# Reordering VectorE and ScalarE ahead of TensorE's products in a hybrid backbone step

## The edit

It moves work inside the three stages and splits three signals in two; no arithmetic, no transfer and no buffer is added or removed.

- Scan: ScalarE takes `erow` in turn 0, ahead of the HGRN2 copies. VectorE takes `la` to `ula` of the next unit (now `gates_of`) at the end of the unit, ahead of the `hattn` collection, and the three `gd` steps ahead of the subtraction; kT is scaled ahead of qT. L1838 waits for E1 as well; L1855 waits for the first `DT` in place of the third (the third is asked for at the output product); L1864 waits for the subtraction of its own direction (`rd`) in place of the whole `res`, which is asked for later.
- RWKV scan: `sm` is taken before the last level's copies into `invT`. Y signals once per direction, and `arb` waits for its own direction.
- Merge: the root of tile m is taken in turn A of tile m + 2, after the first copy; for the last two tiles it stays where it was.

```diff
@@ merge, scalar
+                def root(m):
+                    act.wait_ge(s_var, m + 1)
+                    act.activation(mv[:, 3:4], mv[:, 2:3], ACT.Sqrt).then_inc(s_std, 1)
...
                         n_t += 1
+                        if kind == "A" and m >= 2 and q == 0:
+                            root(m - 2)
...
-                    if kind == "B":
-                        act.wait_ge(s_var, m + 1)
-                        act.activation(mv[:, 3:4], mv[:, 2:3], ACT.Sqrt).then_inc(s_std, 1)
+                    if kind == "B" and m + 2 >= TILES:
+                        root(m)
@@ scan, tensor
                     pe.wait_ge(s.gl, u + 1)
+                    pe.wait_ge(s.E1, u + 1)
...
                     pe.wait_ge(s.A, 2 * u + 2)
-                    pe.wait_ge(s.DT, 3 * u + 3)
+                    pe.wait_ge(s.DT, 3 * u + 1)
...
                             if v == 1:
-                                pe.wait_ge(s.res, u + 1)
+                                pe.wait_ge(s.rd, 2 * u + d + 1)
...
+                    pe.wait_ge(s.res, u + 1)
                     for d in range(2):
                         pe.wait_ge(sd[d].xt, 7 * u + 7)
...
+                    pe.wait_ge(s.DT, 3 * u + 3)
                     for d in range(2):
                         pe.wait_ge(s.vnc, 2 * u + d + 1)
@@ scan, scalar
-                    yield
                     act.wait_ge(s.G, u + 1)
                     if u:
                         act.wait_ge(s_gout, 32 * u)
                     act.activation(erow[:], heads(ps[:, XB:XB + 2, :]), ACT.Exp).then_inc(s.er, 1)
+                    yield
@@ scan, vector
+                    if u == 0:
+                        gates_of(0)
                     dve.wait_ge(s.gsum, u + 1)
                     dve.tensor_copy(g[:], ps[:, YB, 0:8]).then_inc(s.gcopy, 1)
+                    dve.wait_ge(s.er, u + 1)
+                    step(dve.tensor_copy(gd[:, 0, 0:4], ps[:, XB, P - 1:CHUNK:P]))
...
+                    dve.wait_ge(s.er, u + 1)
+                    dve.tensor_tensor(kT[:], kT[:], erow[:], ALU.mult).then_inc(s.DT, 1)
                     dve.tensor_tensor(qT[:], qT[:], erow[:], ALU.mult).then_inc(s.DT, 1)
-                    dve.tensor_tensor(kT[:], kT[:], erow[:], ALU.mult).then_inc(s.DT, 1)
...
+                        dve.tensor_tensor(of_dir(res, d), x[:, d, 1024:1536].rearrange("p (h t) -> p h t", h=4),
+                                          bank(XB + d), ALU.subtract).then_inc(s.rd, 1)
...
+                    if u + 1 < TILES:
+                        gates_of(u + 1)
                     yield
@@ RWKV scan, tensor
-                    t.then_inc(s.Y, 1)
+                        if p % 4 == 3:
+                            t.then_inc(s.Y, 1)
@@ RWKV scan, vector
-                        if k == 2 and u:
-                            dve.wait_ge(s.Y, u)
                         for d in range(2):
+                            if k == 2 and u:
+                                dve.wait_ge(s.Y, 2 * u + d - 1)
                             dve.wait_ge(made, 2 * u + d + 1)
...
+                        if v == LEVELS - 1:
+                            S = state(u)
...
+                            dve.wait_ge(s.ex, 5 * u + 5)
+                            dve.tensor_tensor(sm[:], S[:], wide(emid[:, u % 2]), ALU.mult).then_inc(s.sm, 1)
                         for d in range(2):
                             dve.wait_ge(sd[d].D, HIGH * u + q + 1)
```

More of the change, by code:

```diff
@@ L1728, in scan_stage @@
         s = named(**{n: st.sem("g" + n) for n in
-                     "t tc gsum ula G gcopy kk E1 E2 er D gl egl A DT ks res vn vnc o oc kdec st fin".split()})
+                     "t tc gsum rd ula G gcopy kk E1 E2 er D gl egl A DT ks res vn vnc o oc kdec st fin".split()})
         sd = [named(**{n: st.sem(f"g{n}{d}") for n in "x xt T W wc D".split()}) for d in range(2)]
@@ L2106, in _, with gates_of @@
                 step = Chain(dve, s_dve)
-                def gdn(u):
-                    S, x = state(gstate, u), gx[:, u % 2]
+                def gates_of(u):
+                    x = gx[:, u % 2]
                     dve.wait_ge(s_gx[u % 2], 32 * (u // 2 + 1))
@@ L2116, in gdn @@
                     dve.tensor_tensor(four(ula[:]), per_dir(cum[:]), four(wide(la[:])), ALU.mult).then_inc(s.ula, 1)
-                    yield
+                def gdn(u):
+                    S, x = state(gstate, u), gx[:, u % 2]
+                    if u == 0:
+                        gates_of(0)
                     dve.wait_ge(s.gsum, u + 1)
                     dve.tensor_copy(g[:], ps[:, YB, 0:8]).then_inc(s.gcopy, 1)
+                    dve.wait_ge(s.er, u + 1)
+                    step(dve.tensor_copy(gd[:, 0, 0:4], ps[:, XB, P - 1:CHUNK:P]))
+                    step(dve.tensor_copy(gd[:, 0, 4:8], ps[:, XB + 1, 0:CHUNK:P]))
                     dve.wait_ge(s.gcopy, u + 1)
-                    dve.wait_ge(s.er, u + 1)
+                    dve.tensor_tensor(gd[:, 1, :], gd[:, 0, :], g[:], ALU.subtract).then_inc(s.gl, 1)
                     step(dve.tensor_tensor(ediff[:], heads(ps[:, XB:XB + 2, :]), wide(g[:]), ALU.subtract))
@@ L2124, in gdn @@
                     dve.tensor_scalar(decT[:], ediff[:], 0.0, None, ALU.min).then_inc(s.E2, 1)
-                    step(dve.tensor_copy(gd[:, 0, 0:4], ps[:, XB, P - 1:CHUNK:P]))
-                    step(dve.tensor_copy(gd[:, 0, 4:8], ps[:, XB + 1, 0:CHUNK:P]))
-                    dve.tensor_tensor(gd[:, 1, :], gd[:, 0, :], g[:], ALU.subtract).then_inc(s.gl, 1)
+                    yield
                     yield
@@ L2149, in gdn @@
                     for d in range(2):
-                        step(dve.tensor_tensor(of_dir(res, d), x[:, d, 1024:1536].rearrange("p (h t) -> p h t", h=4),
-                                               bank(XB + d), ALU.subtract))
+                        dve.tensor_tensor(of_dir(res, d), x[:, d, 1024:1536].rearrange("p (h t) -> p h t", h=4),
+                                          bank(XB + d), ALU.subtract).then_inc(s.rd, 1)
+                    dve.wait_ge(s.rd, 2 * u + 2)
                     dve.tensor_tensor(res[:], res[:], wide(be[:]), ALU.mult).then_inc(s.res, 1)
@@ L2768, in back @@
                     yield
-                    act.wait_ge(s.Y, u + 1)
+                    act.wait_ge(s.Y, 2 * u + 2)
                     act.copy(o[:], two(TB)).then_inc(s.oc, 1)
@@ L2811, in front @@
                         if b == 0 and u >= 2:
-                            dve.wait_ge(s.Y, u - 1)
+                            dve.wait_ge(s.Y, 2 * u - 2)
                         if b == 1 and u:
@@ L2862, in solve @@
                         yield
+                        if v == LEVELS - 1:
+                            S = state(u)
+                            if u == 1:
+                                dve.wait_ge(s.state, 32)
+                            if u:
+                                dve.wait_ge(s.fin, 2 * u)
+                                dve.wait_ge(s.Y, 2 * u)
+                            dve.wait_ge(s.ex, 5 * u + 5)
+                            dve.tensor_tensor(sm[:], S[:], wide(emid[:, u % 2]), ALU.mult).then_inc(s.sm, 1)
                         for d in range(2):
@@ L2870, in solve @@
                         if v == LEVELS - 1:
[L2871 to L2878, removed]
+                            dve.wait_ge(s.sm, u + 1)
                             dve.wait_ge(s.efin, u + 1)
```

## The computation

```python
def gdn_chunk_scan(q, k, v, log_a, beta, s0):                      # mixer A, per direction and head
    g = jnp.cumsum(log_a...)                                       # inside a chunk
    decay = jnp.exp(jnp.where(incl, g[..., :, None] - g[..., None, :], -jnp.inf))
    a_mat = jnp.where(strict, beta * (k @ k.T) * decay, 0.0)
    sol = triangular_solve(eye + a_mat, [beta * v, beta * exp(g) * k])   # u, w
    attn = (q @ k.T) * decay
    def step(S, ...):
        v_new = u_c - w_c @ S
        o = (q * exp(g)) @ S + attn_c @ v_new
        S = S * exp(g_last) + k_dec.T @ v_new

def rwkv_scan(r, dec, k, v, kk, a, s0, reverse):                   # mixer D, token by token
    sa = S @ -kk_t
    S = S * w_t + outer(sa, kk_t * a_t) + outer(v_t, k_t);  y_t = S @ r_t

gates = jax.nn.sigmoid(P['merge'])                                 # the merge
out = jnp.sum(gates * einsum('blmc,mcd->blmd', branches, w_branch), axis=2) @ w_out
x = layer_norm(alpha * x + g1 * out, ln1_g, ln1_b)
```

## The kernel as it stood

| | us |
|---|---|
| median of 3 runs (8656.19 to 8670.41) | 8662.72 |
| the profiled execution, its own time | 8671.73 |
| its span, first to last instruction | 8669.7 |
| scan, RWKV scan, merge in layer 0, stretches of the trace | 508, 472, 295 |

### Profiler output for the unedited kernel

One profiled execution on the slowest core, in us unless ns is written; L12 is line 12 of the kernel. 1 busy time (PEld: TensorE's weight loads), 2 busy tenths in 40 slices (PEclk: granted clock), 3 DMA queues, 4 the chain that ended last, 5 costly groups with the idle time before them and its releaser, 6 DMA issues. The chain is left out here.

```text
span 8669.7 us, 83035 instructions
## 1 busy us (share of the span) xinstructions
PE 6922.0 (80%) x30058; PEld 4519.0 (52%) x30058; DVE 5164.9 (60%) x8622; ACT 1683.2 (19%) x3369; POOL 2817.1 (32%) x2734
## 2 busy tenths in 40 slices
PE   7989878798874777777779898787988757777776
PEld 5875768788352222222268667687974522222222
DVE  5532766643547677777555327666535487676774
ACT  1012233211211111111110223332111111111111
POOL 0000002100205777777700000121002067777775
PEclk9989989887987999999989899898879879999999
DMA  4334531121428999999933346311223399999998
GB/s 157 126 115 144 211 137 40 51 59 47 177 79 340 409 410 408 407 402 400 399 119 116 128 138 218 122 40 53 59 100 122 112 367 409 410 407 407 403 400 355
DMA packets 736188, 1952.33 MB, mean 225 GB/s; under 512 B 136137, under 2 KB 260873, under 8 KB 731787
## 3 DMA queue, kind: packets, MB, share of 16 engines
q0 software_dynamic: 368640, 1342.34, 39.1%
q1 hardware_dynamic: 367154, 604.87, 19.9%
HBM read 1807.28 MB, written 145.99 MB: 225 GB/s over the span
## 5 line engine op out<-in xcount | busy, mean ns | idle before, releaser
L713 PE MATMUL expert_acc<-expert_row,expert_diag 128*128 128x512 f32 x4992 | 2435.5, 617 | 897.4 <-DMA expert_row<-in_peer_v,expert_idx 579.0
L713 PEld LDWEIGHTS expert_acc<-expert_row,expert_diag 128*128 128x128 f32 x4992 | 874.5, 192 | 2435.6 <-issue 1332.5
L832 DVE CUSTOM_DVE_ANT_0 expert_junk<-expert_row,expert_h 128x1024 f32<-128x1024 f32 x1280 | 1554.2, 1221 | 908.2 <-DMA expert_row<-in_peer_u,expert_idx 855.7
L676 POOL DMA_INDIRECT expert_row<-in_peer_u,expert_idx x1280 | 1214.8, 949 | 993.5 <-DVE expert_idx L800 559.6
L676 POOL DMA_INDIRECT expert_row<-in_peer_v,expert_idx x1280 | 1226.7, 958 | 496.0 <-issue 297.3
L2090 POOL TENSOR_TENSOR scan_kl<-scan_hkT,scan_ex 128x1024 f32<-128x1024 f32 x70 | 178.9, 2555 | 3094.3 <-ACT scan_ex L2055 3094.3
L745 ACT ACTIVATE expert_diag<-expert_ident,expert_wt 128x128 f32<-128x128 f32 x1248 | 464.0, 397 | 1640.5 <-PE expert_acc L713 1507.6
L381 PE MATMUL proj_ps<-proj_wl,proj_hT 128*128 128x512 f32 (+1 forms) x1600 | 633.6, 396 | 83.3 <-issue 69.5
L381 PE MATMUL proj_ps<-proj_wh,proj_hT 128*128 128x512 f32 (+1 forms) x1600 | 630.6, 394 | 0.0
L381 PE MATMUL proj_ps<-proj_wh,proj_hTl 128*128 128x512 f32 (+1 forms) x1600 | 630.0, 394 | 0.0
L381 PEld LDWEIGHTS proj_ps<-proj_wl,proj_hT 128*128 128x128 f32 x1600 | 305.2, 191 | 155.2 <-issue 86.4
(11 more groups left out here) (466 smaller groups left out, 10545.0 us busy)
## 6 DMA issues: line engine op xcount, KB each, us to landing
proj_w<-in_w_in SPq DMA_DIRECT2D x30, 2048.0 KB, 9.8
na_modw<-in_w_mod_late SPq DMA_DIRECT2D x48, 1024.0 KB, 5.3
mcols_w<-in_w_in SPq DMA_DIRECT2D x32, 1024.0 KB, 6.4
scratch_PR<-proj_o SPq DMA_DIRECT2D x30, 1024.0 KB, 5.3
rprep_xs<-scratch_PR SPq DMA_DIRECT2D x30, 928.0 KB, 12.8
gprep_xs<-scratch_PR SPq DMA_DIRECT2D x30, 768.0 KB, 10.0
scratch_RQ<-rprep_res SPq DMA_DIRECT2D x10, 2304.0 KB, 7.1
rw_x<-scratch_RQ SPq DMA_DIRECT2D x40, 512.0 KB
```

The lines of the kernel that those rows point to most:

```text
L676: pool.indirect_dma_start(out=slot(kind, n), out_offset=None, in_=e.peer_u if kind == "dot" else e.peer_v, in_offset=bass.IndirectOffsetOn ...
L713: mm = pe.matmul(acc[:, i % 2, c, :], diag[:, done % DIAGS, :], slot("sum", n)[:, c * CHUNK:(c + 1) * CHUNK], start=(k == 0), stop=(k == P ...
L832: dve.tensor_tensor_reduce(junk[:, n % 2], slot("dot", n), flat(h[:]), 1.0, 0.0, ALU.mult, ALU.add, hid[:, k:k + 1]).then_inc(s.dot, 1)
```

## Timing with the edit

Change in run time: -1.4%.

The changed kernel takes 8541.52 us (median of 4 runs, 8534.37 to 8546.14); the kernel before, beside it, 8663.19. The ratio is 0.9859 (95% interval 0.9842 to 0.9876): 122 us less, where 153 were forecast. The range held it; the gain is a fifth smaller than forecast. Its profiled execution took 8545.97, with a span of 8544.1.

What follows compares the result with a forecast made beforehand. TensorE was taken to set the time nearly everywhere, with gains only where it idles or runs at its lower clock. Scan 54, RWKV scan 67 and merge 32 sum to 153 off 8662.7, giving 8510 us, range 8482 to 8560.

Steps and rivals of the forecast that it cites:

- `erow` early: Scan: `erow` in turn 0 starts 4.0 us earlier, bringing `a` 3.9 earlier in each of 10 units.
- kT first: Scan: L1855 asks for kT only, so two VectorE steps, 2.26 us, leave its path in each of 10 units.
- The term for the 8 boundaries: Scan: moved gates remove L1821's 1.79 wait but lengthen L1964's to 3.2; lower clock costs 1.0 each, 8 us lost.
- R at 1.00: RWKV scan: early `sm` removes R's 1.97 us wait, and R runs at Y's rate, 5.5 us instead of 10.4.
- B's wait: RWKV scan: TensorE newly waits some 2.3 us for `aak`, which stands behind `base`; B then runs at the lower rate.
- C's wait: RWKV scan: Y's signal per direction cuts C's wait from 1.38 to about 0.4; with C's faster rate, 2.2 us counted.
- Y starts at 1804.25 instead of 1808.74, 4.5: RWKV scan: after the new wait and B at the lower rate, Y still starts 4.5 us earlier per unit.
- without the new wait before B: RWKV scan, high case: if TensorE does not wait for `aak` before B, the stage gains up to 78 us.
- The third rival: Slower: new waits before L1964 (10 places) and B (8) put the clock down lastingly; 8735 us, chance 0.03.
- The first rival: RWKV scan: R stays at the lower clock, so the gain is 123 and the time 8540 us; chance 0.15.
- The wait: Merge: the root leaves the copies' way, so six waits of 4.20 us become 0.67, gaining 21.
- The level: Merge: the first 16 products behind each of six waits leave the lower clock, 1.8 us each, 10.8 in all.

Runs made afterwards that it cites:

- the kernels above: Changed and follow-up kernels with the same stage code; mean scan 482 against 505 us before, RWKV scan 444 against 465, merge 275 to 278 against 293 to 295.
- gates at the old place: Changed kernel with VectorE's steps la to ula back at the head of the next unit: 8504.93 us, ratio 0.9808.
- the kernel with the gates behind `hattn`: Changed kernel with VectorE's steps la to ula right behind the collection into `hattn` instead of ahead of it: 8508.12 us, ratio 0.9827.
- the RWKV part alone: Kernel before with only the RWKV scan's part of the diff: 8629.45 us against 8667.97, ratio 0.9954.
- the three kernels without the wait: Changed kernel with `aak` masked inside `base` (8480.87 us); that plus gates behind `hattn` (8462.1); the latter with the state product waiting for all DT (8494.27).

## Review

### Why the prediction was right, and where it was off

| term | forecast | the changed kernel's profile | mean over the kernels above |
|---|---|---|---|
| scan | 54 | 56 | 2 × 23 = 46 |
| RWKV scan | 67 | 38 | 2 × 21 = 42 |
| merge | 32 | 36 | 2 × 17.6 = 35 |

The means add up to 123, the gain of 122 within 1 us. The forecast of 153 was 8 too large in the scan and 25 in the RWKV scan, and 3 too small in the merge. The time lies inside the forecast's range.

**Scan.** The path was as worked out: `erow` early gives VectorE 4 us, kT first 2.26, and L1861 comes 6.3 earlier in nine units and 4.9 in one, 62 as forecast. (Two readings were more even than the rows: 20.6 holds in eight units, the first of each layer has 23.4 and 22.0; the wait before L1855 is 1.70 to 3.94, not near 3.31 in all 10.) The term for the 8 boundaries was too small: the forecast took 1.0 for each, 8 in all, and gates as changed against gates at the old place is 482 against 469, 25 in both layers. About 12 of these are at the boundary itself, 1.64 of longer wait and 1.6 because the level behind it is down for 3.4 us, less the 1.79 that goes. The rest is more time at the lower level in the units behind; the kernel with the gates behind `hattn` has such stretches too, without the wait of 3.11, so their cause stays open. What the forecast did not count makes the loss good in part: before, 6.8 us of lower level stood near the waits of L1838 and L1855 in nine of ten heads (3.4 in the other); now 3.4 us stand there in three heads and none in seven. Two terms were off, with opposite sign, and that the sum came out near is in part luck.

**RWKV scan, the step that failed.** The first half was right: R at 1.00 in 5.45 (5.5 forecast), B's wait 2.35 (2.3), B at the lower level, 3.78 (3.4), C's wait 0.30 (0.4). A unit in which the level was back by Y took 71.2 in place of 78.4, 7.2 for the 6.7 forecast. The step that failed is "Y starts at 1804.25 instead of 1808.74, 4.5", with Y at its old 9.15: the forecast put the lower level at B only. It lasts from 3.4 to 27 us behind the same wait of 2.3, and where it covers Y it costs 8 us (17.3 for 9.1), more than the 4.5. It covered Y in three of the eight units of the changed kernel, and in three in the RWKV part alone (81.2, 81.5, and 77.9 in a unit before the last, which takes 69 otherwise). In the three kernels without the wait units take 65.0 to 70.9, and the RWKV scan gains 2 × (465 − 414) = 102 in all, more than the 78 that the forecast gave for "without the new wait before B".

The third rival named this mechanism, as a case that would reverse the sign: it happened at B in three of eight units and cost some 3 × 8 = 25 us, not 225. (It counted the wait before L1964 at 10 places; the gates stand ahead of it at 8.) The first rival (R stays at the lower level) gave 8540, nearly the measured time, by a mechanism that was wrong: R is at 1.00 everywhere. A total that fits is no proof of a term. The Trainium skill (TensorE: Matmul & The Clock Gate, section "Why this matters for your kernels") puts the fall of the level at longer idle gaps than R's. The traces differ: it fell around the wait of 1.97 in all 10 units before, and putting back that wait alone, by taking `sm` late again, brought R back to 0.50.

**Merge.** The wait gave 21, as forecast. The level gave 13 in place of 11, since four of the other five stretches behind the wait were 0.7 to 1.1 longer than the one shown, near the upper bound; all six take 7.1 now. That is 34 of a mean of 35.

**What stays open.** The moment of the fall sorts the units (above), but by reading alone: no run here moved that moment while all else stayed, and why the level falls earlier or later against the same wait is not shown. That the long stretches need the wait was shown by taking it away.

### What to carry to other kernels

When a step is moved ahead on a busy engine, follow what stands behind it on that engine to the next product that waits, and price that wait by the slow products behind it, not by its own length: 2.3 us of wait cost up to 14 us of a unit here (81.5 against 67.4). Split a long block of small steps (as `base`) at the point where another engine's next need becomes ready, and put small steps that are needed late (as the gates) into the idle time that a later wait leaves. And compare a stage over all executions at hand before a term is called measured.

### What was not expected of the hardware

With waits of 1.06 and 1.07 us before B, TensorE's granted clock went from 1.00 to 0.50 for 3.4 us in all four units that had them. The length of a wait does not decide it alone: in the scan the output products stayed at 1.00 behind 1.47 us in all 10 units of the kernel before, and with the gates at the old place the row sums stayed there behind 1.79. At equal waits of 2.33 to 2.35 us before B the lower level lasted 3.4 to 27.3 us in the same program, on the same work: a stage of the same instructions took 433 to 461 us, and which of the two layers got the long stretches changed from one kernel to the next.
